# Sums of weights kept in DRAM, another order of the row blocks, and squares on ScalarE, in one decoder layer on eight cores

**Trace summary.** One profiled execution on the slowest core, in us unless ns is written; L12 is line 12 of the kernel. 1 busy time (PEld: TensorE's weight loads), 2 busy tenths in 40 slices (PEclk: granted clock), 3 DMA queues, 4 the chain that ended last, 5 costly groups with the idle time before them and its releaser, 6 DMA issues.

```text
span 4589.8 us, 66707 instructions; the slowest of 8 cores (4581.9 to 4589.8 us)
## 1 busy us (share of the span) xinstructions
PE 4408.1 (96%) x25760; PEld 2260.8 (49%) x26160; DVE 2477.5 (54%) x3597; ACT 627.5 (14%) x1032; POOL 372.0 (8%) x627
## 2 busy tenths in 40 slices
PE   7999999999989999989999999799999999999996
PEld 4666666676534444444444444344444444444443
DVE  0244333443587544366664564777544466763656
ACT  0111111111101111041010010111111131010111
POOL 2000000000000000000000011100000000000002
PEclk9999999999999999999999999899999999999998
DMA  9221111112244444735455456644444645444553
GB/s 130 37 36 35 33 33 33 33 34 37 47 83 83 75 82 87 167 57 86 85 90 88 79 100 121 147 75 81 79 85 85 148 74 92 83 86 76 90 108 102
DMA packets 110551, 365.08 MB, mean 80 GB/s; under 512 B 10656, under 2 KB 22944, under 8 KB 107936
## 3 DMA queue, kind: packets, MB, share of 16 engines
q0 software_dynamic: 95616, 314.61, 40.5%
q1 hardware_dynamic: 14624, 46.18, 3.0%
HBM read 656.45 MB, written 18.87 MB: 147 GB/s over the span
## 4 chain that ended last, share of the span: by engine, by line
PE 90%; DVE 4%; issue 3%; ACT 1%; DMA 1%; POOL 0%; DVEq 0%; ACTq 0%; POOLq 0%
PE pb L321 90%; DVE arena L330 2%; ACT arena L327 1%; DVE slabs L330 1%; DVE small L339 1%; DMA arena<-x_t 1%; DMA slabs<-w_ffn_down 0%; DVE small L951 0%; PE pb L324 0%; DVE arena L346 0%; DVE arena L336 0%; DMA slabs<-w_out 0%; DVE arena L339 0%; POOL arena L111 0%; ACT L327 0%
## 5 line engine op out<-in xcount | busy, mean ns | idle before, releaser
L321 PE MATMUL pb<-arena,slabs 128*128 128x512 bf16 x13800 | 3091.7, 382 | 118.8 <-DVE slabs L330 47.5
L321 PEld LDWEIGHTS pb<-arena,slabs 128*128 128x128 bf16 x14120 | 1387.8, 99 | 1769.6 <-issue 161.0
L321 PE MATMUL pb<-slabs,arena 128*128 128x128 bf16 (+1 forms) x9904 | 1198.7, 282 | 22.8 <-DVE arena L336 11.6
L321 PEld LDWEIGHTS pb<-slabs,arena 128*128 128x128 bf16 x9984 | 736.8, 112 | 475.1 <-issue 27.3
L330 DVE TENSOR_TENSOR arena<-pb,arena 128x512 f32<-128x512 f32 (+1 forms) x605 | 460.8, 772 | 473.0 <-PE pb L321 467.7
L330 DVE TENSOR_TENSOR arena<-arena,pb 128x512 f32<-128x512 f32 x555 | 380.6, 686 | 403.0 <-PE pb L321 400.6
L327 ACT ACTIVATE arena<-pb 128x512 f32<-128x512 f32 (+2 forms) x419 | 245.5, 586 | 2416.6 <-PE pb L321 1268.5
L330 DVE TENSOR_TENSOR slabs<-slabs 128x2048 bf16<-128x2048 bf16 (+1 forms) x620 | 484.4, 820 | 14.3 <-DMA slabs<-w_ffn_up 1.2
L318 DVE CAST arena<-pb 128x512 bf16<-128x512 f32 x144 | 99.6, 691 | 616.1 <-PE pb L321 616.0
L111 POOL DMA_DIRECT2D slabs<-w_in x232 | 123.0, 532 | 2057.4 <-PE pb L321 1842.0
L330 DVE TENSOR_TENSOR tmps<-tmps,pb 128x512 f32<-128x512 f32 x220 | 150.8, 685 | 131.1 <-PE pb L321 130.5
(11 more groups left out here) (48 smaller groups left out, 938.8 us busy)
## 6 DMA issues: line engine op xcount, KB each, us to landing
slabs<-w_in POOLq DMA_DIRECT2D x232, 512.0 KB, 5.7
slabs<-w_ffn_gate POOLq DMA_DIRECT2D x88, 512.0 KB, 5.8
slabs<-w_ffn_up POOLq DMA_DIRECT2D x88, 512.0 KB, 5.6
slabs<-w_ffn_down POOLq DMA_DIRECT2D x88, 512.0 KB, 7.2
slabs<-w_conv_o POOLq DMA_DIRECT2D x32, 512.0 KB, 6.6
slabs<-w_out POOLq DMA_DIRECT2D x32, 512.0 KB, 11.3
arena<-x SPq DMA_DIRECT2D x16, 1024.0 KB, 26.5
arena<-x_t POOLq DMA_DIRECT2D x24, 512.0 KB, 27.2
```

The costliest lines, as they stand in the source:

```text
L321: sch.op("pe", lambda e: e.matmul(out, lhsT, rhs, start=start, stop=stop, skip_group_check=onto), reads, writes)
```

**Starting point.**

| | us |
|---|---|
| time of three runs, median | 4592.38 (4591.93 to 4737.97) |
| the profiled execution, its own time | 4591.35 |
| its span on the slowest core | 4589.8 |
| TensorE busy with matmuls | 4408.1 (96%) |
| VectorE busy | 2477.5 (54%) |
| ScalarE busy | 627.5 (14%) |
| TensorE busy in 1265 to 1380 (attention ends, mixer starts) | 97.2 of 115, clock 0.91 |
| TensorE busy in 1955 to 2070 (output projection ends) | 101.6 of 115, clock 0.97 |
| TensorE busy in 2760 to 2875 (first half's last down part) | 103.0 of 115, clock 0.95 |
| TensorE busy in 2875 to 2990 (second half starts) | 92.2 of 115, clock 0.88 |
| TensorE busy in 3680 to 3795 (second output projection ends) | 103.8 of 115, clock 0.97 |

**Reference program.**

```python
proj = x @ w_in                      # x: 2048 tokens x 2048, per core; w_in: 2048 x 19456
q, k, v, u, c_gate, b_gate, g_attn, g_conv = split(proj)      # q, k, v 3072 each, the rest 2048 each
attn = dilated_band_attention_of_3_groups(q, k, v) @ w_attn_o  # 24 heads of 128, mixed to 1024
conv = (b_gate * causal_conv3(c_gate * u)) @ w_conv_o
merged = (sigmoid(g_attn) * attn + sigmoid(g_conv) * conv) @ w_out
x = layer_norm(2 ** 0.25 * x + merged, ln1_g, ln1_b)
hidden = silu(x @ w_ffn_gate) * (x @ w_ffn_up)                # 5632 wide
x = layer_norm(2 ** 0.25 * x + hidden @ w_ffn_down, ln2_g, ln2_b)
```

**Modification.** The sums of weights for the products of u, c, b and the two gates (37 pairs of column blocks) are made once, in steps between those of attention, and stored in DRAM as bfloat16; both halves then load them ready made on SyncE's queue. The output projection and the last down part take row blocks 0 to 2 first, column block by column block, and then row blocks 3 to 7 one at a time; they borrow room of the arena for 8 (of arena and half sums for 6) more slabs. Of the steps put off by `soon`, one is issued in a slot and not all that are due. The second norm's row sums come with the last addition, its squares are summed on ScalarE, and its shift is always on VectorE. The down parts are 16, 14 and 14 chunks wide and not 14, 14 and 16. In the first half the loads of x for the second follow job 13 directly.

```diff
 JB_C, JB_B, JB_GA, JB_GC = JB_U + 16, JB_U + 32, JB_U + 48, JB_U + 64
-PARTS = ((0, 14), (14, 28), (28, 44))
+PARTS = ((0, 16), (16, 30), (30, 44))
...
     at_d = nc.dram_tensor("attn_keep", [128, 8192], BF16, kind="Internal").ap()
+    ws_d = nc.dram_tensor("w_sums", [37, 128, 7168], BF16, kind="Internal").ap()
...
+    S_fetch = [dsem(f"s_fetch{i}") for i in range(NSLAB - 1)]
+    S_half = [dsem(f"s_half{i}") for i in range(2)]
+    S_xslab = [dsem(f"s_xslab{i}") for i in range(8)]
+    xslabs = {}
...
             slab_of[self.i] = self
-            self.buf = B_slab[self.i]
-            self.view = slabs[:, self.i, :]
+            if self.i in xslabs:
+                self.view, self.bufs, sem = xslabs[self.i]
+            else:
+                self.view, self.bufs, sem = slabs[:, self.i, :], [B_slab[self.i]], S_slab[self.i]
+            self.buf = self.bufs[0]
             if src is not None:
-                sch.dma("pool", S_slab[self.i], self.view, src, writes=[self.buf])
+                sch.dma("pool", sem, self.view, src, writes=self.bufs)
...
                 slab_of[self.i] = None
-                free_slabs.append(self.i)
+                if self.i not in xslabs:
+                    free_slabs.append(self.i)
+    def lend(offs, halves=False):
+        assert not xslabs
+        for k, o in enumerate(offs):
+            xslabs[100 + k] = (vb(o, 2048), cl(o, 4 * KB), S_xslab[k])
+        if halves:
+            xslabs[200] = (slabs[:, NSLAB - 1, :], B_half, S_slab[NSLAB - 1])
+        free_slabs.extend(xslabs)
+    def lend_end():
+        for k in xslabs:
+            assert slab_of.get(k) is None and k not in free_slabs
+        xslabs.clear()
...
-    def quad_steps(src_a, src_b, R, fin):
+    def quad_steps(src_a, src_b, R, fin, kept=None):
...
+        def fetch():
+            a, b, c = st["a"], st["b"], st["c"] = Slab(None, 1), Slab(None, 1), Slab(None, 1)
+            hh = st["half"] = rr["half"] % 2
+            rr["half"] += 1
+            src = ws_d[PAIRS.index(kept)]
+            for n, x in enumerate((a, b, c)):
+                sch.dma("sp", S_fetch[x.i], x.view, src[:, 2048 * n:2048 * n + 2048], reads=[B_ws[kept]], writes=[x.buf])
+            sch.dma("sp", S_half[hh], slabs[:, NSLAB - 1, hh * 1024:(hh + 1) * 1024], src[:, 6144:7168],
+                    reads=[B_ws[kept]], writes=[B_half[hh]])
...
         out = []
+        pre = [fetch] if kept is not None else [pre0, pre1, pre2, pre3]
         for n, (nm, l, r) in enumerate(PRODS):
-            out.append((8, lambda nm=nm, l=l, r=r: prod(nm, l, r), [pre0, pre1, pre2, pre3] if n == 0 else None))
+            out.append((8, lambda nm=nm, l=l, r=r: prod(nm, l, r), pre if n == 0 else None))
...
                 for k, f in enumerate(ev[0][2]):
-                    later(1.15 if k == 0 else 0.6, f, ev[0][1], 3 if k == 0 else 0)
+                    later(0 if len(ev[0][2]) == 1 else 1.15 if k == 0 else 0.6, f, ev[0][1], 3 if k == 0 else 0)
...
                     steps.append((0, lambda: give_tiles(t_ucb), None))
-                steps += quad_steps(w_in[jb + ja], w_in[jb + ja + 1], R, fin)
+                steps += quad_steps(None, None, R, fin, jb + ja)
...
-            steps += quad_steps(w_in[JB_GA + ja], w_in[JB_GA + ja + 1], R, fin_g)
+            steps += quad_steps(None, None, R, fin_g, JB_GA + ja)
             steps += [(8, lambda x=x, s=s, f=step_a: f(x, s), None) for x in range(2) for s in range(2)]
-            steps += quad_steps(w_in[JB_GC + ja], w_in[JB_GC + ja + 1], R,
-                                lambda x, s, v, b, t, gc=gc, f=fin_g: f(x, s, v, b, t, gc))
+            steps += quad_steps(None, None, R, lambda x, s, v, b, t, gc=gc, f=fin_g: f(x, s, v, b, t, gc), JB_GC + ja)
...
     ROWS = [(cb, tb) for cb in range(4) for tb in range(8)]
-    SLANT = ROWS[:18] + [jb for t in range(6) for jb in ((3, t), (2, t + 2))] + ROWS[30:]
+    SPLIT = [(cb, tb) for cb in range(4) for tb in range(3)] + [(cb, tb) for tb in range(3, 8) for cb in range(4)]
...
                     w, sl_ = wrow(cb, kc)
-                    mm(bk[:, :], lhs(kc, tb), w, kc == 0, kc == nK - 1, [sl_.buf] + lhs_cells(kc, tb), [bb])
+                    mm(bk[:, :], lhs(kc, tb), w, kc == 0, kc == nK - 1, sl_.bufs + lhs_cells(kc, tb), [bb])
...
             if each_slot is not None:
-                each_slot(nxt == len(jobs))
+                each_slot(nxt)
             tg["n"] += 1
-            due = [x for x in tg["q"] if x[0] <= tg["n"]]
-            tg["q"] = [x for x in tg["q"] if x[0] > tg["n"]]
-            for x in due:
-                x[1]()
+            if tg["q"] and tg["q"][0][0] <= tg["n"]:
+                tg["q"].pop(0)[1]()
...
+    junk = tmps[:, 0:2, :].rearrange("p a b -> p (a b)").bitcast(BF16)[:, 0:2048]
+    B_junk = Buf("junk")
...
         t0 = h * 1024 + tb * 128
-        parts = ((0, 2048),) if tb < 6 else ((0, 1024), (1024, 2048))
+        last = h == 1 and tb == 7
+        parts = ((0, 1024), (1024, 2048)) if last else ((0, 2048),)
+        sch.op("dve", lambda e: e.tensor_reduce(out=sm[:, 24:25], in_=sm[:, 0:4], axis=AX.X, op=ALU.add), [Bs], [Bs])
+        vts(sm[:, 25:26], sm[:, 24:25], -1.0 / D, None, ALU.mult, None, [Bs], [Bs])
+        sch.op("act", lambda e: e.activation(out=junk, in_=yv, func=AF.Square, bias=sm[:, 25:26], scale=1.0,
+                                             accum_out=sm[:, 29:30]), cy + [Bs], [Bs, B_junk])
+        act(sm[:, 28:29], sm[:, 29:30], AF.Sqrt, [Bs], [Bs], bias=EPS, scale=1.0 / D)
         def norm():
-            ln_rstd(tb)
+            vrecip(sm[:, 26:27], sm[:, 28:29], [Bs], [Bs])
+            vtt(sm[:, 27:28], sm[:, 25:26], sm[:, 26:27], ALU.mult, [Bs], [Bs])
...
             c = cy[a // 256:b // 256]
-            vtt(yv[:, a:b], yv[:, a:b], lnp[:, 1, a:b], ALU.add, c + c_lnp, c, eng="pool" if tb < 5 else "dve")
+            vtt(yv[:, a:b], yv[:, a:b], lnp[:, 1, a:b], ALU.add, c + c_lnp, c)
...
-        soon(1, norm)
+        soon(2, norm)
         for k, (a, b) in enumerate(parts):
-            soon(3 + k, lambda a=a, b=b: gain(a, b))
-            soon(4 + k, lambda a=a, b=b: shift(a, b))
+            soon(4, lambda a=a, b=b: gain(a, b))
+            soon(4, lambda a=a, b=b: shift(a, b))
...
                 soon(1, norm, True)
-                soon(5, lambda: transposes(tb))
+                soon(5 + min(tb, 4), lambda: transposes(tb))
...
-        return token_gemm(lhs, lhs_cells, 16, [w_o[i] for i in range(16)], SLANT, done)
+        lend([RC + 4 * KB * i for i in range(4)] + [RE + 4 * KB * i for i in range(4)])
+        left = token_gemm(lhs, lhs_cells, 16, [w_o[i] for i in range(16)], SPLIT, done)
+        lend_end()
+        return left
...
-        load_lnq(0)
-        load_lnq(1)
-        t_p = ([RC + 28 * KB, RC + 30 * KB], [RE + (24 + 2 * i) * KB for i in range(4)])
+        t_p = [RE + (24 + 2 * i) * KB for i in range(4)]
...
                             assert not combs
-                            give_tiles(t_p[0])
+                            give_tiles(t_p)
...
                 first = 2
-            elif p == 1:
-                steps.append((0, lambda: (take_tiles(t_p[0]), give_tiles(t_p[1])), None))
...
                 steps = part_steps(p + 1, *PARTS[p + 1])
-                if p == 0:
-                    steps.pop(0)[1]()
                 nxt_pre = list(steps[0][2])
-            else:
-                take_tiles(t_p[1])
+            if p == 0:
+                take_tiles(t_p)
+                load_lnq(0)
+                load_lnq(1)
+            elif p == 2:
+                take_tiles(t_p)
...
                         load_lnq(cb + 2)
+                elif p == 1:
+                    vtt(yv[:, cs], bk[:, :], yv[:, cs], ALU.add, [bb] + cc, cc)
                 else:
-                    vtt(yv[:, cs], bk[:, :], yv[:, cs], ALU.add, [bb] + cc, cc)
-                if p == 2:
-                    ln_part(h, tb, cb)
+                    sm, Bs = small[:, tb, :], B_small[tb]
+                    sch.op("dve", lambda e: e.scalar_tensor_tensor(
+                        out=yv[:, cs], in0=bk[:, :], scalar=1.0, in1=yv[:, cs], op0=ALU.mult, op1=ALU.add,
+                        accum_out=sm[:, cb:cb + 1]), [bb] + cc, cc + [Bs])
                     if cb == 3:
-                        ln_var(tb)
...
-            def slot(last, p=p):
-                cnt["n"] += 1
-                if last and nxt_pre:
+            def slot(nxt, p=p):
+                if nxt == 32 and nxt_pre:
                     nxt_pre.pop(0)()
-                if p == 2 and h == 0 and cnt["n"] in (16, 24, 32, 40):
-                    q = (cnt["n"] - 16) // 8
-                    for s in range(2):
-                        load_xt(XT[1], 1024, s, 2 + s, q)
+                if p == 2 and h == 0 and nxt >= 13 and cnt["n"] < 8:
+                    load_xt(XT[1], 1024, cnt["n"] % 2, 2 + cnt["n"] % 2, cnt["n"] // 2)
+                    cnt["n"] += 1
...
```

(70 more changed lines are left out.)

**Outcome.** The kernel now needs 3.8% more time.

The change makes the kernel slower. Its profiled execution took 4762.44 us on the slowest core against 4591.35 us before; the ratio of the comparable runs is 1.038, with a 95% interval of 1.0336 to 1.0425. The forecast was 4537 us with a range of 4490 to 4580.

What follows compares the result with a forecast made beforehand. The prediction took TensorE to bound the kernel, with losses where VectorE is full. Gains of 90 us minus 35 us of stalls and held-up work left 55 us, so 4537 us, with a range of 4490 to 4580.

Steps and rivals of the forecast that it cites:

- The preparation's stores may hold VectorE under attention: 5.: In attention, the stores of the prepared weight sums may hold up VectorE, set down as a loss of 5 us.
- room on VectorE: In attention, VectorE was said to have room for the 37 sums put back there; no separate size given.
- The clock falls with the idle time.: Behind attention and at the second half's start, idle time lowers the granted clock to 0.91 and 0.88.
- The sums taken out of the mixers give 25 + 35 us.: In the mixers, 71 products lose their sums, 3.1 us each; with the clock, 25 us in the first half, 35 second.
- Spaced norms give 15 us at the end: At the kernel's end, spaced norms without the statistics shorten the tail from 35 to about 20 us: 15 gained.
- staggered transposes 15 us: Behind the two output projections, staggered transposes gain 15 us together.
- stalls for slabs cost 25 + 5 us: Early slab demand stalls the output projections 10 to 15 us per half, 25 together; the last down parts 5 for both.
- The sum of zero: Outside the sums: 15 us from norms and 15 from transposes gained, against slab stalls of 25 and 5 lost.
- The strongest way to the slower side: In all four products, early slab demand stalls TensorE by 25 us or more and the clock falls: about 4615 us.

**Why the prediction was wrong.**

The main cause of the slowdown is the order of work on two engines' queues beside attention; the amount of it costs little once the order is right. The kernel prepares sums of weights between attention's steps. Its loads are issued on GpSimd's queue and wait there for the store of the buffer they overwrite, which itself comes only when VectorE has reached that pair's sums, and the next head's weights, issued on the same queue, wait behind them; TensorE waited 145.7 us in 13 waits for those weights, and attention became 231.6 us longer. With nothing changed but GpSimd's order (a head's weights issued one head earlier) these waits vanished, attention became 134.4 us shorter, and the time fell from 4762 to 4628 us (from 1.038 to 1.0081 of the kernel before). The second cause is the same on VectorE: its sums wait for the store of their target buffer, and the evictions of projections wait behind them, 71.8 us of TensorE's time with the weights ahead. With a second buffer and another order of the sums added, these waits fell to 3.5 us, attention became 92 us shorter again and the time was 4539 us, 0.9884 of the kernel before (0.9856 to 0.9913). Without the preparation, with the sums made in the mixers as before and the rest of the change in place, the kernel took 4598.79 us in its one execution against 4590.86 us: the loss is the preparation's.

The Trainium skill, page "PSUM — Partial Sum Buffer", section "Engine vs sequencer instructions", says that the queues of ScalarE, VectorE and GpSimd are strictly first in, first out. This case's trace agrees: three loads of weights, with 0.34 us at most between them, were issued within 3 us of the load ahead of them, which had waited 8.05 us for a store.

Point by point:

- *"The preparation's stores may hold VectorE under attention: 5."* This is the step that failed: 5 us were set down for the preparation beside attention, and attention took 231.6 us more. The forecast looked at room on VectorE. Room was indeed there: before, VectorE was 46.20 of 115 us busy in a stretch of attention and the DMA share was 0.19, and the kernel with the weights issued a head ahead, a second buffer and the sums reordered does all the work at a cost in attention of 5.3 us (1269.0 against 1263.7). But the forecast never asked which queue each wait sits in and what stands behind it. It saw the stores on VectorE as a small term and GpSimd's queue not at all.
- *No stall from bandwidth under attention:* the forecast set down nothing for it, and this holds. The kernel with both waits gone moved 150 GB/s at a DMA share of 0.66 in a stretch where TensorE was busy 114.47 of 115 us. A slab of weights took 13.5 us to land there between 120 and 1260 us, and 5.1 us before the change; issued a head ahead, this is hidden. With the wrong order and all steps of the preparation on 16 columns in place of 2048, under 1% of the bytes, attention lost 77 us in place of 231.6, and GpSimd's queue still stood 699.0 us until stores of 1.4 us (and 4.9 us for the smallest) were done. So the order costs by itself, and more when the steps are long; whether by the bytes, by the stores or by the sums was not parted.
- *The clock falls with the idle time.* This held: the granted clock was 0.88 in a stretch of attention with 90.75 us of matmuls in 115 us, and 1.00 before. It accounts for most of what is left between the 145.7 + 40.4 = 186.1 us of new waits and 231.6 us: from 120 to 1490 us TensorE was idle 186.2 us, and its matmuls took 1183.83 us at a mean clock of 0.93; before, at 1.00, it was busy 1134.86 of the 1140 us from 120 to 1260.
- *The sums taken out of the mixers give 25 + 35 us.* Right in total. From the end of attention, the kernel with both waits removed needed 4540.9 - 1269.0 = 3271.9 us, and the one that makes its sums in the mixers, with all else equal, 4598.3 - 1262.3 = 3336.0 us: 64 us, from one profile of each.
- *Spaced norms give 15 us at the end, staggered transposes 15 us, and stalls for slabs cost 25 + 5 us.* The sum of zero was near, by luck, for the sizes were not. This part of the change alone took 4598.79 us against 4590.86 us. The tail behind the last matmul went from 35 to about 30 us only: a row block takes 12.45 us there, in which VectorE waits 2.58 and 1.76 us for ScalarE's squares and scaling and works the rest. A wait of 20.0 us at the start of the second half disappeared, for which the forecast has no term of its own. The waits for the norms and ScalarE, where the transposes are, rose from 11.6 + 4.6 to 17.5 + 13.3 us and did not fall. The stalls for w_out were 12.4 us (0.2 before), half of the 25, and those for w_ffn_down 4.5 us, less than the 6.9 us before.
- *The strongest way to the slower side* was placed in the four products with early slabs, 4615 us. The kernel did become slower, by 3.8%, but at another place, and the forecast gave a chance of 0.03 to a loss of over 2%.

The Trainium skill's page "DMA: Bandwidth & Descriptors", section "Issuing engines are not separate DMA queues", says that transfers issued from different engines share the same 16 DMA engines. The longer landing of the weights while SyncE's stores run (12.8 us, 5.1 us before) agrees with that; the loss, though, went with the order of issue.

What stays open: how the 231.6 us would split if VectorE's wait alone were removed; this was not tried, and the 134.4 and 92 us hold for this order of removal. Nor were the second buffer and the new order of the sums tried apart. It was not tried either which part of the rest of the change, taken alone, gains or loses.

**What to carry to other kernels.**

Before putting background work between the steps of a full engine, list for each new instruction its queue, what it waits for, and what comes behind it in that queue; a load that waits for its own buffer's store also holds every load behind it, and ends the lead that the queue had. Issue what the critical engine needs next ahead of such a load, and let no sum wait for the store of its own target (here by a second buffer and another order of the sums). Free shares of VectorE and DMA say that the work fits, not that it can be put there without waits.

**What the runs showed of the hardware.**

Two levels of DMA traffic made next to no difference to TensorE once no weights came late: 35 GB/s at a share of 0.20 in the kernel before and 130 GB/s at 0.58 in the one with both waits gone (weights a head ahead, second buffer, sums reordered), between 120 and 1260 us, with TensorE busy 1134.86 and 1131.23 of 1140 us. What did change was the time a slab takes to land, 5.1 us against 13.5 us.

Taking one wait away raised another: with the weights on time, the waits for VectorE's evictions rose from 40.4 us in 13 to 71.8 us in 20. Probably the stalls for weights had given VectorE time to catch up; no run tests this. A wait's total in a trace is no safe measure of what is left when another is removed.
